# Another order of the opening: squares ahead of rounding, second key unit and third modulation pair earlier

## The diff under test

In `STREAM`, the second key unit moves ahead of the modulation pairs 2 and 3. ScalarE squares tiles 5, 6 and 7 each one step earlier, makes the high part of the second key unit between its reads of tiles 6 and 7, and does slice 2 ahead of its reading of modulation pair 3. VectorE scales tiles 4 and 5 each one step earlier, makes the low part of the second key unit between its reads of tiles 6 and 7, and takes the third pair's gains between the two low parts of the late halves. TensorE adds up the rows of the third pair ahead of the late products of slice 0, and its columns after the first of them. The work itself is the same.

```diff
--- before.py
+++ after.py
@@ -69,8 +69,8 @@
 
 
 STREAM = [("xt", tile) for tile in range(TT // 2)] + mod1_units(0) + [("w", W_K01)] + mod1_units(1)
-STREAM += [("xt", tile) for tile in range(TT // 2, TT)]
-for u in range(1, KEY_UNITS):
+STREAM += [("xt", tile) for tile in range(TT // 2, TT)] + [("w", W_K01 + 1)] + mod1_units(2) + mod1_units(3)
+for u in range(2, KEY_UNITS):
     STREAM += mod1_units(2 * u) + mod1_units(2 * u + 1) + [("w", W_K01 + u)]
 STREAM += [("w", w) for w in range(W_K23, W_Q)]
 
@@ -524,20 +524,24 @@
             h_high(0, 0)
             square(4)
             read_mod1(1)
+            square(5)
             h_high(1, 0)
-            square(5)
+            square(6)
             read_x(4)
-            square(6)
+            square(7)
             read_x(5)
-            square(7)
             read_x(6)
+            weights_hi(W_K01 + 1, 1)
             read_x(7)
             h_high(0, 1)
+            read_mod1(2)
             h_high(1, 1)
+            h_high(2, 0)
+            h_high(2, 1)
+            read_mod1(3)
             act.wait_ge(setup_done, 1)
             act.activation(ones_r[:, :], ones[:, :], ACT.Copy).then_inc(ones_r_done, 1)
-            read_mod1(2)
-            for kt in range(2, KT):
+            for kt in range(3, KT):
                 if kt % 2 == 0:
                     weights_hi(W_K01 + kt // 2, 1)
                 for part in range(2):
@@ -792,23 +796,29 @@
             make_h(0, 0)
             weights_lo(W_K01, 1)
             h_low(0, 0)
+            scale_x(4)
             mods1(1)
             make_h(1, 0)
-            scale_x(4)
+            scale_x(5)
             h_low(1, 0)
-            scale_x(5)
             read_x(4)
             scale_x(6)
             read_x(5)
             scale_x(7)
             read_x(6)
+            weights_lo(W_K01 + 1, 1)
             read_x(7)
             make_h(0, 1)
             make_h(1, 1)
             h_low(0, 1)
+            mods1(2)
             h_low(1, 1)
-            mods1(2)
-            for kt in range(2, KT):
+            for part in range(2):
+                make_h(2, part)
+            for part in range(2):
+                h_low(2, part)
+            mods1(3)
+            for kt in range(3, KT):
                 for part in range(2):
                     make_h(kt, part)
                 if kt % 2 == 0:
@@ -1173,14 +1183,14 @@
             first_keys(1, EARLY)
             for i in range(5, TT):
                 turn_x(i)
+            mod1_rows_acc(2)
             wait_h(0, 1)
             pe.wait_ge(xt_raw[1], TT)
-            first_keys(0, LATE)
-            mod1_rows_acc(2)
+            first_keys(0, LATE[:1])
+            mod1_cols(2)
+            first_keys(0, LATE[1:])
             wait_h(1, 1)
-            first_keys(1, LATE[:2])
-            mod1_cols(2)
-            first_keys(1, LATE[2:])
+            first_keys(1, LATE)
             mod1_rows_acc(3)
             for kt in range(2, KT):
                 if kt % 2 == 0:
```

## What the kernel has to compute

```python
cond = jax.nn.silu(c)
mod = cond @ ada_w[l] + ada_b[l]
sh1, sc1, gt1, sh2, sc2, gt2 = [m[:, None, :] for m in jnp.split(mod, 6, axis=-1)]
h = rms_norm(x, norm_mix_g[l]) * (1.0 + sc1) + sh1
...
q, k, v, g = jnp.split(h @ w_in, [RET_QK, 2 * RET_QK, 2 * RET_QK + RET_V], axis=-1)
...
k = rotate_pairs(k, cos, sin) * (RET_DK ** -0.5)
```

## The kernel as it stood

| | before |
|---|---|
| median of 3 runs | 405.07 us (403.47 to 407.12) |
| the profiled execution, time | 404.29 us |
| its span, slowest core (of eight) | 402.4 us (399.5 to 402.4) |
| TensorE busy | 367.0 us (91%) |
| VectorE busy | 280.7 us (70%) |
| ScalarE busy | 213.4 us (53%) |
| mean transfer rate | 260 GB/s |
| chain that ended last | TensorE 51%, issue 26%, VectorE 11%, transfers 6% |

### Its profile

One profiled execution on the slowest core, in us unless ns is written; L12 is line 12 of the kernel. 1 busy time (PEld: TensorE's weight loads), 2 busy tenths in 40 slices (PEclk: granted clock), 3 DMA queues, 4 the chain that ended last, 5 costly groups with the idle time before them and its releaser, 6 DMA issues.

```text
span 402.4 us, 5060 instructions; the slowest of 8 cores (399.5 to 402.4 us)
## 1 busy us (share of the span) xinstructions
PE 367.0 (91%) x1886; PEld 292.7 (73%) x1886; DVE 280.7 (70%) x380; ACT 213.4 (53%) x307; POOL 37.4 (9%) x48
## 2 busy tenths in 40 slices
PE   0795899998899999999999999989969999999993
PEld 0564577775578888889888887767848888888882
DVE  3645353694204489975799639988868889888874
ACT  3644232340001255857542239878369898797852
POOL 1220000056022231000000000011010000000000
PEclk9987999999999999999999999999997999999998
DMA  7999566247997069999889965799999999999801
GB/s 194 328 345 334 168 212 215 99 127 242 276 290 268 2 185 285 345 334 335 305 260 347 347 213 154 223 289 333 329 344 327 335 331 332 347 317 329 293 2 52
DMA packets 29058, 104.53 MB, mean 260 GB/s; under 512 B 3493, under 2 KB 3625, under 8 KB 28906
## 3 DMA queue, kind: packets, MB, share of 16 engines
q1 hardware_dynamic: 28522, 102.83, 79.0%
q0 software_dynamic: 368, 1.31, 1.0%
q10 hardware_dynamic: 144, 0.07, 0.1%
HBM read 103.67 MB, written 0.52 MB: 259 GB/s over the span
## 4 chain that ended last, share of the span: by engine, by line
PE 51%; issue 26%; DVE 11%; DMA 6%; ACT 2%; SPq 1%; POOL 1%; POOLq 0%; DVEq 0%; ACTq 0%
PE bank L1082 15%; PE bank L1083 14%; PE bank L1084 14%; DVE wsplit L718 6%; PE bank L1292 4%; DMA keys_stage<-mod_in 3%; DMA stage<-mod_in 3%; PE bank L1117 1%; PE bank L1135 1%; DVE bank L949 1%; DVE ut L718 1%; SPq L421 1%; PE bank L1106 1%; DVE z L968 1%; PE bank L1125 1%
## 5 line engine op out<-in xcount | busy, mean ns | idle before, releaser
L484 ACT ACTIVATE wsplit<-stage 128x1024 fp32r<-128x1024 f32 x60 | 62.4, 1061 | 79.6 <-PE bank L1084 45.4
L718 DVE TENSOR_TENSOR wsplit<-stage,wsplit 128x1024 fp32r<-128x1024 f32 x60 | 74.2, 1276 | 16.8 <-ACT wsplit L484 16.8
L1082 PE MATMUL bank<-xt,wsplit 128*128 128x512 f32 x128 | 53.3, 416 | 4.4 <-DVE xt L718 4.2
L1083 PE MATMUL bank<-xt,wsplit 128*128 128x512 f32 x128 | 51.1, 399 | 0.0
L1084 PE MATMUL bank<-xt,wsplit 128*128 128x512 f32 x128 | 50.9, 398 | 0.0
L718 DVE TENSOR_TENSOR wsplit<-mlp_stage,wsplit 128x1024 fp32r<-128x1024 f32 x32 | 37.4, 1219 | 6.4 <-ACT wsplit L484 6.3
L1082 PEld LDWEIGHTS bank<-xt,wsplit 128*128 128x128 f32 x128 | 24.6, 192 | 14.0 <-issue 3.7
L484 ACT ACTIVATE wsplit<-mlp_stage 128x1024 fp32r<-128x1024 f32 x32 | 31.6, 1058 | 0.0
L1082 PE MATMUL bank<-wsplit,h2t 128*128 128x512 f32 x64 | 26.6, 415 | 2.6 <-DVE h2t L718 2.6
L1084 PEld LDWEIGHTS bank<-xt,wsplit 128*128 128x128 f32 x128 | 24.7, 193 | 5.6
L1083 PEld LDWEIGHTS bank<-xt,wsplit 128*128 128x128 f32 x128 | 24.8, 194 | 4.5
(11 more groups left out here) (177 smaller groups left out, 743.7 us busy)
## 6 DMA issues: line engine op xcount, KB each, us to landing
stage<-weights_in SPq DMA_DIRECT2D x60, 512.0 KB, 10.1
stage<-mod_in SPq DMA_DIRECT2D x32, 512.0 KB, 9.0
mlp_stage<-weights_in SPq DMA_DIRECT2D x32, 512.0 KB, 11.7
rows_stage<-weights_in SPq DMA_DIRECT2D x15, 512.0 KB, 11.0
stage<-xtok_in SPq DMA_DIRECT2D x11, 512.0 KB, 11.1
zt_stage<-weights_in SPq DMA_DIRECT2D x8, 512.0 KB, 10.5
x_stage<-weights_in SPq DMA_DIRECT2D x7, 512.0 KB, 10.8
keys_stage<-mod_in SPq DMA_DIRECT2D x6, 512.0 KB, 12.7
```

The costliest lines, as they stand in the source:

```text
L484: act.activation(split_part(s, 0), staged_unit(p), ACT.Copy).then_inc(hi_made, 1)
L718: return v.tensor_tensor(into, value, high.bitcast(F32), ALU.subtract)
L1082: mm(into, stationary(0), moving(0), start=start, stop=False)
L1083: mm(into, stationary(0), moving(1), start=False, stop=False)
```

## On the chip

Faster: a run takes 0.81% less time than it did.

The changed kernel takes 400.98 us (median, 400.27 to 405.35), the kernel before 405.02 us in the same measurement. The ratio is 0.9919, 95% interval 0.9891 to 0.9946: 3.3 us faster (2.2 to 4.4).

What follows compares the result with a forecast made beforehand. The prediction held that a chain from x tile to product, not TensorE's own work, bounds the changed stretch. Savings of 1.2, 1.07 and 1.56 us (3.8 us) plus 0.3 us of clock make 4.1 us, giving 401.0 us, range 398.0 to 404.9.

Steps and rivals of the forecast that it cites:

- Start of the late products: Ahead of the late products: tile 7 squared once loaded, its turning about 1.4 us earlier; 1.2 us off their 38.24 us start.
- The third pair's rows: On TensorE: the third pair's rows, 1.07 us, move into the wait ahead of the late products.
- The 1.56 us wait ahead of slice 2 gone: On TensorE ahead of slice 2: having its weights and gains early takes away the 1.56 us wait.
- The key unit's low part on VectorE: Ahead of VectorE's read of tile 7: about 1.2 us spent on the key unit, partly in the shadow of the turning.
- The clock: In the late products: about 3.3 us ran at 1.2 GHz; up to 1.7 us could come back, 0.3 us counted.
- All of it reaches the end: From about 50 us TensorE is filled and its progress releases later transfers, so the 4.1 us should reach the end.
- The rival: In the opening: the key unit's 512 KB lands late, ScalarE waits, the opening grows 1 to 2 us, to 406.5 us.

## Looking back

### Why the prediction was right, and where a step missed

Times from the start of the span, and lengths of stretches, are medians of the eight cores unless said otherwise.

**The result.** The forecast was 401.0 us; 400.98 us was measured, 3.3 us (2.2 to 4.4) below before by the ratio, against 4.1 us forecast. That the times agree to 0.02 us is luck: one part cost more than it was counted at and others brought more, as the steps below show.

**The main cause.** Slice 2 of the keys had to wait for a chain that started only behind the first late products: the rows of the third modulation pair, their read, columns, gains, and slice 2 itself. The change starts that chain inside a wait that TensorE has anyway. With the third pair moved alone, the stretch from the first product to slice 2 was 22.9 us instead of 26.7 us and the kernel took 0.9899 of the time before (0.9846 to 0.9953), on another chip than the result's. In the full change it is 22.1 us. At full clock the part of it from the late products to slice 2 fell from 8.6 to 5.8 us by the pair's move, which is 2.8 of the 3.9 us that the whole change took off the way to slice 2 at full clock (an estimate: 23.8 to 19.85 us).

**Start of the late products, forecast 1.2 us earlier.** Right. The median start went from 38.3 to 37.1 us. In the cores with no slow stretch ahead of it, the way there from the first product took 15.15 us before and 14.05 us after. Tile 7's square no longer stands behind the read of tile 5, its turning waits 0.53 us instead of 2.13, and it starts 1.7 us earlier (forecast 1.4 us); 0.6 us of that is lost again to the key unit's low part (below).

**The third pair's rows, 1.07 us, moved into a wait.** Right: they run ahead of the late products, and 2.24 us of wait remain behind them.

**The 1.56 us wait ahead of slice 2 gone.** The size was right, half of the reason was not. Together with the rows this was forecast as 2.6 us; at full clock the stretch from the late products to slice 2 went from 8.6 us (the old order, kept at full clock by filler matmuls) to 5.8 us, 2.8 us. The forecast put the wait down to weights and gains. With the pair moved alone the wait was gone as well, with the key unit in its old place; with the key unit moved alone 0.70 us of it stayed. So both stood in the chain, but earlier gains are enough, and the weights need not have moved.

**The key unit's low part on VectorE, counted as partly hidden.** This step missed. The forecast took the move to be needed and, by its own figures, counted its price at 0.2 us (1.2 us off the start of the late products, where tile 7's turning gains 1.4 us). Moved together with the rest it lengthens TensorE's wait ahead of the late products by 0.6 us, from 1.62 to 2.23 us, and in 13 of 16 cores TensorE then ran part of the late products at 1.2 GHz, against 4 of 16 without the move. On one chip the kernel with the unit left in place took 414.81 us and the full change 417.02 us; from first product to slice 2 they took 20.4 and 21.9 us. The change is faster than before in spite of this part.

**The clock, counted as 0.3 us of at most 1.7.** Right in kind. In the old order the slow stretch cost 1.9 us between the late products and slice 2 (10.5 against 8.6 us with the fillers), and after the change it still costs 1.6 us in most cores (7.4 against 5.8 us), so about 0.3 us came back there. Ahead of the late products slow stretches cost 1.3 us in the median before (16.46 against 15.15 us) and 0.7 us after (14.76 against 14.05 us); how much of that difference is chance was not isolated.

**All of it reaches the end.** In the median, yes: slice 2 begins 4.6 us earlier, its way to the end is the same (351.9 and 352.2 us), and the median span fell by 4.0 us. But the time is that of the slowest core, and in the profiled executions the largest span fell by 3.1 us. After the change the cores lie further apart: slice 2 begins at 42.3 to 46.6 us, where it began at 47.8 to 50.1, so its latest start moved by 3.5 us only. In the two slowest cores themselves it moved by 2.1 us (48.41 to 46.32 us), and their way to the end shortened by 1.0 us (354.0 to 353.0). The wider spread may be why 3.3 us was measured and not 4.1; the interval (2.2 to 4.4) does not exclude 4.1. The rival, that the key unit's load would come late and make the opening longer, did not come about: in all eight cores its high part began straight behind the read of tile 6, with no wait, in the slowest one at 34.10 us.

### What to carry to other kernels

When an engine must wait anyway, look for the head of the next chain and start it inside that wait; here that alone took 2.8 us off the opening at full clock, of the 3.9 us that the whole change took off it, with no work removed. When a change has several parts, measure one left out, too: a part that helps a little alone (the wait ahead of slice 2 fell from 1.56 to 0.70 us here) can cost in company (20.4 to 21.9 us from first product to slice 2), once another part has already freed what it was meant to free. And read how far a gain has come in every core, since the metric takes the slowest.

### What the runs showed of the hardware

A wait 0.6 us longer went with a further loss of 1.6 us in most cores. But the last wait alone does not tell where the clock falls. TensorE has two waits close together, ahead of tile 7's turning and ahead of the late products. Their lengths are those of cores at full clock:

| kernel | wait ahead of the turning, us | wait ahead of the late products, us | cores with a 1.2 GHz stretch in 30 to 50 us |
|---|---|---|---|
| before | 2.13 | 2.63 | 8 of 8 |
| key unit moved alone | 2.13 | 3.08 | 8 of 8 |
| third pair moved alone | 2.13 | 1.62 | 7 of 8 |
| full change, in two profiles | 0.53 | 2.23 | 13 of 16 |
| the same, key unit left in place, in two profiles | 0.53 | 1.62 | 4 of 16 |
| both waits filled with small matmuls | none | none | 0 of 8 |

The same 1.62 us went with 7 of 8 cores behind a wait of 2.13 us and with 4 of 16 behind one of 0.53 us. What exactly decides it these runs do not show.

The chips differ by 4% on the same kernel: before took 405.02 us on one and 420.75 and 421.07 us on the others. Windows of the slowest core of the kernel with the filled waits, on one of the other chips, show where: the granted clock is 1.00 from 180 to 220 us and 0.81 from 320 to 360 us, with TensorE busy for all of the 40 us, while from 30 to 50 us it is 1.00.
